# A reordered router chain, another order of the last weight transfers, and a final sum built in PSUM

## The chip, the cores and the metric

The kernel runs on one core of one Trainium2 chip. The metric is the time of one execution in device microseconds. Three executions of the kernel before gave 555.58, 555.96 and 564.75 us, a median of 555.96 us. The profile is of a fourth one, which took 561.13 us, 559.2 us of it between its first and last instruction. TensorE multiplies, VectorE (DVE), ScalarE (ACT) and GpSimd (POOL) work elementwise, and SyncE (SP) here only issues DMAs.

## The reference

One layer over 256 tokens of width 1024: adaLN and RMSNorm, two sparse-attention mixers in parallel, a gated merge and an output projection, then a mixture of experts, then a last RMSNorm. The change touches what follows the mixers:

```python
h = rms_norm(x, g_norm2[l]) * (1.0 + sc2) + sh2
lg = hf @ w_router_group + b_router_group            # 4 groups, the best one is taken
le = hf @ w_router_expert + b_router_expert          # 8 experts in each group
top_p, top_i = lax.top_k(jax.nn.softmax(le_g, axis=-1), EXPERT_TOPK)    # 2 experts
...
for e in range(N_EXPERTS):                           # 32 experts
    ye = (jax.nn.silu(hf @ w_expert_gate[e]) * (hf @ w_expert_up[e])) @ w_expert_down[e]
    out = out + comb[:, e:e + 1] * ye
x = x + gt2 * out
return rms_norm(x, g_final)
```

Each expert has a gate and an up matrix of 1024x256 and a down matrix of 256x1024, 1 MB (1,048,576 bytes) each in fp32: 96 of them for the layer.

## The kernel before, in words

All 32 experts' weights are streamed from HBM. Tokens are first sorted to experts. The router's logits (L1939) go to VectorE, which finds the group and the two experts (L1395 to L1451) and leaves a 0/1 table `sel`. TensorE counts with it (bank `pos`, L1965 to L1971), which gives each token a place in its expert's block. VectorE builds `pick` (L1481), a 0/1 matrix by which TensorE gathers the tokens of a block of experts (L1985) from `x1hi` and `x1lo`, the two fp32r halves of the normed rows `x1n`; ScalarE and VectorE copy the gathered tiles out as `xgT` (L941, L1515). VectorE also ranks the experts by their number of tokens (`ranking`, `ranked`, L1487 to L1509), TensorE moving the tables by small products (`turn_table` L1993, `put_in_places` L2000 to L2002). The ranking yields `order`: SP needs it for the numbers of experts 6 and up, while experts 0 to 5 are fixed.

The experts are computed in ten units: units 0 to 3 of two experts with 64 places each, units 4 to 9 of four experts with 32. One unit is, on TensorE: gate and up as one product of 512 columns for each of 8 row tiles (`gate_up`, L2016), the transposes of pick for the way back (L2067, L2071), the scatter of the unit before (L2043), the gather of the block to come, the transpose of the activations (L2081), and `down` (L2029). Around it ScalarE and VectorE make silu, its product with up (`act_rows`, L1553), the weighted result `y` in fp32r halves (L1571, L962, L1576) and add the scattered rows to `x1` (L1525). After unit 9 all four scatters are added, VectorE reads the count that says whether a further round is needed, branches, and the last norm runs over `x1` (L973 to L986, L1591 to L1599).

What sets the order: each engine's program is written out by hand, with semaphores between. SP's queue issues a transfer when its slot is free. There are six slots for gate and up pairs and four for downs. The pair of expert i+6 waits for the `gate_up` of the unit of expert i, the down of i+4 for its `down` (`stream`). The ten pieces that come first (six pairs, four downs) are issued while the mixer still runs, the pair of expert 5 last, since its slot `fifth` lies over `x1n` and waits for `x1lo`. Of the 96 matrices 16 are loaded so, and 80 go through `stream`.

## Time and profile before

| | before |
|---|---|
| median of three executions | 555.96 us |
| the profiled execution | 561.13 us, span 559.2 us |
| TensorE, VectorE, ScalarE, GpSimd busy | 446.4, 258.9, 165.2, 113.7 us |
| read from HBM | 159.47 MB, 287 GB/s over the span |
| chain that ended last | PE 59%, DMA 20%, DVE 14% |

The page cuts the span into 40 slices of 14 us. From slice 25 to slice 37 the row of moved bytes stands between 380 and 425 GB/s; the two slices before these hold the part between router and first unit, the last two the end. A timeline lists instructions by start, the chain of waits lists what the end waited for, and a table of stretches gives, for a piece of the span, each engine's busy time, TensorE's granted clock (1.00 is 2.4 GHz, 0.50 is 1.2 GHz), the busy share of the DMA engines and the bytes moved. An fp32 product counts as two matmul rows, an fp32r one as one.

### The profile page before, as it was taken

What the parts mean: (1) busy time and instruction counts of PE and PEld (TensorE: products, weight loads), DVE (VectorE), ACT (ScalarE), POOL (GpSimd) and SP (SyncE); (2) the same over time, 40 slices, a digit from 0 to 9 for tenths busy, and PEclk for the clock granted to TensorE, in tenths of its full rate; (3) what the DMA queues carried; (4) which work ended last, traced back from release to release, by engine and by line L of the source; (5) the groups of instructions that cost most, each with busy time, mean ns of one, the idle gap of its engine ahead of it and who ended that gap; (6) DMA issues with size and microseconds to landing.
All of it is one profiled execution on the core that took longest, in us unless ns stands there. A gap on an engine that the chain in (4) does not pass through costs nothing.

```text
span 559.2 us, 8513 instructions
## 1 busy us (share of the span) xinstructions
PE 446.4 (80%) x3399; PEld 308.1 (55%) x3399; DVE 258.9 (46%) x618; ACT 165.2 (30%) x313; POOL 113.7 (20%) x44
## 2 busy tenths in 40 slices
PE   2659999999799885997996999999493847575771
PEld 0339999869689564896894655544241413212130
DVE  2250602357738839859728335645423221312154
ACT  4044544632846255533332111111110100100013
POOL 3018975633330005306603000000000000000000
PEclk9859999999899997998996789999988878777696
DMA  8989965529357985644699149999999999999902
GB/s 293 406 223 350 278 207 167 153 76 343 110 204 257 359 310 172 207 151 159 228 397 335 50 168 425 414 401 401 406 422 425 421 423 420 424 422 421 380 39 79
DMA packets 52991, 161.14 MB, mean 288 GB/s; under 512 B 5737, under 2 KB 31442, under 8 KB 40658
## 3 DMA queue, kind: packets, MB, share of 16 engines
q1 hardware_dynamic: 52096, 158.91, 74.8%
q10 hardware_dynamic: 786, 1.60, 0.8%
q8 instruction: 29, 0.48, 0.4%
q14 instruction: 16, 0.13, 0.1%
q0 software_dynamic: 64, 0.02, 0.0%
HBM read 159.47 MB, written 1.05 MB: 287 GB/s over the span
## 4 chain that ended last, share of the span: by engine, by line
PE 59%; DMA 20%; DVE 14%; ACT 2%; issue 2%; SPq 2%; DVEq 0%; ACTq 0%
PE bank L1657 20%; PE bank L2016 15%; DMA extra<-in_w_expert_up_dram 7%; DMA ring<-in_w_expert_up_dram 6%; DMA ring<-in_w_ada_dram 4%; DMA fifth<-in_w_expert_up_dram 3%; PE bank L2029 3%; PE bank L1918 3%; PE bank L1985 2%; PE bank L1628 2%; PE bank L2043 2%; PE bank L1757 1%; DVE stats L1220 1%; SPq L594 1%; DVE probs L1216 1%
## 5 line engine op out<-in xcount | busy, mean ns | idle before, releaser
L511 POOL TENSOR_TENSOR ring_lo<-ring,whi 128x2048 fp32r<-128x2048 f32 x22 | 101.4, 4621 | 157.8 <-ACT whi L736 157.8
L2016 PE MATMUL bank<-ring,xgT 128*32 128x512 f32 (+1 forms) x336 | 81.6, 687 | 23.5 <-DMA ring<-in_w_expert_up_dram 10.3
L2016 PEld LDWEIGHTS bank<-ring,xgT 128*32 128x32 f32 (+1 forms) x336 | 23.6, 131 | 79.7 <-issue 79.7
L2029 PE MATMUL bank<-ring,aT 128*32 128x512 f32 (+1 forms) x64 | 37.1, 734 | 25.5 <-DMA more<-in_w_expert_down_dram 24.6
L2016 PE MATMUL bank<-extra,xgT 128*32 128x512 f32 (+1 forms) x96 | 51.6, 700 | 0.0
L736 ACT ACTIVATE whi<-ring 128x2048 fp32r<-128x2048 f32 (+1 forms) x25 | 46.2, 1861 | 5.3 <-DMA ring<-in_w_in_dram 5.3
L1657 PE MATMUL bank<-whi,hThi 128*128 128x256 f32 (+1 forms) x144 | 41.6, 289 | 5.5 <-DVE ring_lo L1110 5.5
L1657 PE MATMUL bank<-ring_lo,hThi 128*128 128x256 f32 (+1 forms) x144 | 41.4, 288 | 0.0
L1657 PE MATMUL bank<-whi,hTlo 128*128 128x256 f32 (+1 forms) x144 | 41.4, 288 | 0.0
L2016 PE MATMUL bank<-fifth,xgT 128*32 128x512 f32 (+1 forms) x80 | 41.2, 675 | 0.0
L1551 DVE SCALAR_TENSOR_TENSOR thg<-thg,bank 128x256 f32<-128x256 f32 x10 | 4.2, 421 | 78.0 <-ACT thg L956 78.0
L1571 DVE SCALAR_TENSOR_TENSOR y<-bank,yw,gt2bc 128x512 f32<-128x512 f32 x20 | 15.0, 751 | 52.9 <-PE bank L2029 52.9
L962 ACT ACTIVATE yhi<-y 128x512 fp32r<-128x512 f32 x20 | 12.6, 630 | 89.4 <-DVE y L1571 89.4
L2029 PE MATMUL bank<-more,aT 128*32 128x512 f32 (+1 forms) x128 | 37.2, 735 | 0.0
L2029 PE MATMUL bank<-extra,aT 128*32 128x512 f32 (+1 forms) x64 | 37.1, 735 | 0.0
L1657 PE MATMUL bank<-hThi,whi 128*128 128x256 f32 x128 | 36.8, 287 | 0.0
L1657 PE MATMUL bank<-hTlo,whi 128*128 128x256 f32 x128 | 36.2, 283 | 0.0
L1657 PE MATMUL bank<-hThi,ring_lo 128*128 128x256 f32 x128 | 36.2, 283 | 0.0
L1628 PE MATMUL bank<-ring,condB 128*32 128x256 f32 x384 | 26.3, 422 | 10.8 <-DMA ring<-in_w_ada_dram 5.8
L2029 PEld LDWEIGHTS bank<-ring,aT 128*32 128x32 f32 (+1 forms) x64 | 8.1, 138 | 47.0 <-issue 45.8
L1657 PEld LDWEIGHTS bank<-whi,hThi 128*128 128x128 f32 x144 | 28.6, 198 | 5.8 <-issue 5.8
L956 ACT ACTIVATE thg<-bank 128x256 f32<-128x256 f32 x10 | 3.8, 384 | 92.2 <-PE bank L2016 92.2
(356 smaller groups left out, 1061.5 us busy)
## 6 DMA issues: line engine op xcount, KB each, us to landing
ring<-in_w_ada_dram SPq DMA_DIRECT2D x24, 1024.0 KB, 9.3
ring<-in_w_expert_gate_dram SPq DMA_DIRECT2D x21, 1024.0 KB, 11.4
ring<-in_w_expert_up_dram SPq DMA_DIRECT2D x21, 1024.0 KB, 14.3
ring<-in_w_in_dram SPq DMA_DIRECT2D x16, 1024.0 KB, 9.4
more<-in_w_expert_down_dram SPq DMA_DIRECT2D x16, 1024.0 KB, 16.2
ring<-in_w_expert_down_dram SPq DMA_DIRECT2D x8, 1024.0 KB, 12.3
extra<-in_w_expert_down_dram SPq DMA_DIRECT2D x8, 1024.0 KB, 13.9
extra<-in_w_expert_gate_dram SPq DMA_DIRECT2D x6, 1024.0 KB, 13.2
```

The lines of the kernel that those rows point to most:

```text
L511: eng.tensor_tensor(lo[:, w], chunk(kind, n)[:, w], hi[:, w].bitcast(F32), ALU.subtract).then_inc(wlo_pool if by_pool(kind, n) else wlo_dv ...
L594: sp.dma_start(pair_slot(i)[:, q, :], w[number].rearrange("o (p k) n -> p (o k n)", p=P)).then_inc(pair_landed[i % DOUBLES], 16)
L736: act.activation(split_part(kind, n)[0][:, w], chunk(kind, n)[:, w], ACT.Copy).then_inc(whi_ready, 1)
L962: act.activation(yhi[:, s], y[:, s], ACT.Copy).then_inc(yhi_ready, 1)
L1571: dve.scalar_tensor_tensor(y[:, s], bank[4 + n][:, :], yw[pb][:, 0:1], gt2bc[:, s], ALU.mult, ALU.mult).then_inc(y_ready, 1)
L1628: ins = pe.matmul(b[32 * q:32 * q + 32, 0:CH], condB[:, k, :], w[:, k % 2, q * CH:(q + 1) * CH], start=(k == 0), stop=(k == KD - 1), tile_ ...
L1657: ins = pe.matmul(dst, stationary(k)[u], moving(k)[v], start=(k == 0 and j == 0), stop=(k == KD - 1 and j == 2))
L1918: ins = pe.matmul(b[:, n * S:(n + 1) * S], w[u][:, i, (t % 4) * P:(t % 4) * P + P], o[v][:, i, :], start=(i == 0 and j == 0), stop=(i == P ...
L1985: ins = pe.matmul(bank[half][:, j * 256:(j + 1) * 256], src[:, m, k * P:(k + 1) * P], pick[d % 2][:, m, :], start=(n == 0), stop=(n == 3))
L2016: ins = pe.matmul(bank[2 + pb][rows_of, :], xgT[d % 2][:, k, pb * P + j * width:pb * P + (j + 1) * width], pair_slot(first + j)[:, :, k * ...
L2029: ins = pe.matmul(bank[4 + half][rows_of, :], aT[:, t, rows_of], down_slot(first + j)[:, t, half * 512:half * 512 + 512], start=(t == 0), ...
L2043: ins = pe.matmul(bank[6 + n % 2][:, :], putT[b][:, m * P:(m + 1) * P], y[:, half * 512:half * 512 + 512], start=(q == 0), stop=(q == 1))
```

## The change

In three places. **Router to first unit:** `x1n` is gone. ScalarE writes `x1hi` from `x1` with the norm's factor, a half of the tokens at a time, VectorE writes `x1lo` in one pass for each half (`low_rows`), and GpSimd's subtraction goes. `sel` is made before the experts' weights `comb`. The counts for the ranking get a bank of their own, so that `pick` waits for two small products alone; the slots count from 1 (iota with base 1), which saves a subtraction. Three of six filler products (`stay_warm`) go. The first gather fills four banks side by side, with the last half of `x1lo` last; the ranking and the placing of the tables run between the gathers, ahead of unit 0. **Transfers:** the pair of expert 5 no longer waits for `x1lo`. Unit 0 multiplies gate first and up after, and SP sends the gates of experts 6 and 7 after the first. The downs of experts 24 to 27 are issued behind the pairs of 30 and 31, the last four downs then, without a wait, into the slots of pairs 2 and 3, those of experts 30 and 31 in two halves of columns. **Finish:** after unit 8's activations `x1` is copied by fp32 products with the identity into four banks, `down` of unit 8 follows `gate_up` of unit 9, and the weighted rows of units 8 and 9 are added in fp32 straight into these banks; ScalarE squares them from there as they are ready, VectorE multiplies by the gain, and the two halves of the output leave from two queues. The branch for further rounds comes behind all this, its count is read before unit 8's `down`.

```diff
@@ SP: stream and last_downs @@
+                def last_downs():
...
+                    for half in range(2):
+                        for i, number in zip(range(TAIL_FIRST + 2, EXPERTS), numbers_of):
...
+                            sp.dma_start(down_slot(i)[:, :, half * 512:half * 512 + 512], w[:, :, half * 512:half * 512 + 512]).then_inc(
+                                tail_landed[half], 16)
...
+                        if u == 0:
+                            sp.wait_ge(gate_first, r + 1)
+                            for i, number in zip(nexts, numbers_of):
+                                gate_and_up(i, number, parts=(0,))
+                        sp.wait_ge(gu_done, r * UNITS_IN + u + 1)
...
+                        if u == TAIL - 1:
+                            continue
+                        if u == TAIL:
+                            first, n, _ = MOE[u - 1]
...
+                    last_downs()
@@ VectorE: low rows, picks, the last units @@
-                do(dve.tensor_scalar(to0, from0, tiny[:, 4:5], None, ALU.mult))
-                dve.tensor_scalar(to1, from1, tiny[:, 5:6], None, ALU.mult).then_inc(x1n_ready, 1)
...
+                    dve.scalar_tensor_tensor(by_blocks(x1lo, m), by_rows(x1, m), tiny[:, 4 + m:5 + m], by_blocks(x1hi, m).bitcast(F32),
+                                             ALU.mult, ALU.subtract).then_inc(lo_ready, 1)
...
+                    if source is table:
+                        low_rows(1)
+                        ranking()
+                        dve.wait_ge(comb_ready, 1)
...
+                        count = dve.value_load(mosti[0:1, 0:1], min_val=0, max_val=2 * S)
...
+                    weighted(TAIL, y)
+                    weighted(TAIL + 1, y_last)
...
+                    for n in range(3):
+                        gain(n)
@@ TensorE: gathers, gate_up of unit 0, the finish @@
+                def first_gathers():
+
+                    pe.wait_ge(pick_ready, 1)
+                    for n, (src, ready, m) in enumerate((s, w, m) for s, w in ((x1hi, hi_ready), (x1lo, lo_ready)) for m in range(M)):
+                        pe.wait_ge(ready, m + 1)
+                        for k in range(4):
+                            ins = pe.matmul(gathered(k, True), src[:, m, k * P:(k + 1) * P], pick[0][:, m, :], start=(n == 0), stop=(n == 3))
...
+                    parts = (slice(0, 1), slice(1, 2)) if u == 0 else (slice(0, 2),)
...
+                def start_finals(r):
+
+                    pe.wait_ge(sc_drained, 4 * (r + 1) * TAIL)
+                    for m, half in FINALS:
+                        pe.matmul(final_bank(m, half)[:, :], ident[:, :], half_row(x1, m, half), start=True, stop=False)
...
+                        first_gathers()
                         turn_table()
-                        drained(pe, "pos")
+                        gather(0, 2, r)
+                        put_in_places()
+                        gather(0, 3, r)
+                        drained(pe, "counts")
...
-                    for m in range(M):
-                        scatter((r + 1) * UNITS_IN - 1, 1, m)
...
+                        if u == TAIL:
+                            start_finals(r)
...
+                    down(TAIL, r)
+                    add_finals(TAIL, y, r)
+                    pe.wait_ge(aT_ready, (r + 1) * UNITS_IN)
+                    down(TAIL + 1, r)
+                    add_finals(TAIL + 1, y_last, r)
```

TensorE from `sel` to unit 0, before (L1957 are filler products, L1993 turns the table):

```order
L1965 MATMUL bank2<-sel_174,tri_52 128x64 [waits act_drained,sel_ready]
L1966 MATMUL bank2<-sel_174,ones_51 128x32
L1967 MATMUL bank2<-sel_174,ones_51 128x32
L1968 MATMUL bank2<-sel_174,ones_51 128x32
L1971 MATMUL bank2<-ones_51,sel_174 32x1 x4
L1957 MATMUL bank7<-gt2bc_147,ident_50 128x512 x2
L1985 MATMUL bank0<-pick0_155,x1hi_150 128x256 [waits pick_ready,lo_ready,hi_ready]
...
L1985 MATMUL bank0<-pick0_155,x1hi_150 128x256 [waits xgT_act,pick_ready]
...
L1993 MATMUL bank6<-ident_50,table_175 64x128 [waits key_ready]
L2016 MATMUL bank2<-ring_49,xgT0_153 64x512 [waits pair_landed1,xgT_act,pair_landed0,dve_drained]
```

and after the change:

```order
L2047 MATMUL bank2<-sel_176,tri_52 128x64 [waits act_drained,sel_ready]
L2048 MATMUL bank2<-sel_176,ones_51 128x32
L2050 MATMUL bank3<-sel_176,ones_51 128x32 [waits dve_drained]
...
L2054 MATMUL bank3<-ones_51,sel_176 32x1 x4
L2065 MATMUL bank0<-pick0_155,x1hi_150 128x256 [waits hi_ready,pick_ready]
L2065 MATMUL bank4<-pick0_155,x1hi_150 128x256
...
L2065 MATMUL bank0<-pick0_155,x1lo_151 128x256 [waits lo_ready]
L2086 MATMUL bank6<-ident_50,table_177 64x128 [waits dve_drained,comb_ready]
L2077 MATMUL bank0<-pick0_155,x1hi_150 128x256 [waits xgT_act,pick_ready]
L2093 MATMUL bank7<-places_183,tableT_182 128x64 [waits places_ready]
```

Two filler products between counts and gather are gone, and two small products instead of eight stand ahead of the wait of `pick`; the table is turned and put in its places (L2093) among the gathers.

VectorE behind the choice of experts, before (L1457 makes the slots, L1487 starts the ranking, L1502 and L1503 end it):

```order
L1449 TENSOR_TENSOR table_175<-r4_170,r8_171 128x2x32 [waits dve_step]
L1451 TENSOR_TENSOR sel_174<-r4_170,r8_171 128x64
L1457 SCALAR_TENSOR_TENSOR table_175<-bank2,sel_174 128x2x32 [waits sel_ready,product_done]
...
L1481 TENSOR_TENSOR pick0_155<-iota_slot_53,table_175 128x512 [waits dve_drained,key_ready]
L1483 TENSOR_TENSOR pickw0_157<-pick0_155,table_175 128x512 [waits pick_ready]
L1515 TENSOR_SCALAR xgT0_153<-bank1,modP_69 128x256 [waits xg_done]
...
L1487 TENSOR_SCALAR ahead_182<-keys_183,key_col_186 64x32
...
L1502 COPY placed_176<-bank7 128x128 [waits placed_done]
L1503 CAST order_177<-bank7 32x32
```

and after:

```order
L1489 TENSOR_TENSOR r8_173<-r8_173 128x16
L1491 TENSOR_TENSOR sel_176<-r4_172,r8_173 128x64 [waits dve_step]
L1495 TENSOR_REDUCE r1_175<-r4_172 128x2 [waits rt_exp]
...
L1510 TENSOR_TENSOR table_177<-r4_172,r8_173 128x2x32 [waits dve_step]
L1515 SCALAR_TENSOR_TENSOR table_177<-bank2,sel_176 128x2x32 [waits sel_ready,product_done]
L1533 TENSOR_TENSOR pick0_155<-iota_slot_53,table_177 128x512 [waits dve_drained]
L1445 SCALAR_TENSOR_TENSOR x1lo_151<-x1_70,tiny_66,x1hi_150 128x128x8 [waits hi_ready]
L1545 TENSOR_TENSOR keys_185<-bank3,rank_row_54 64x32 [waits product_done]
...
L1560 COPY tableT_182<-bank6 64x256 [waits table_turned]
L1539 TENSOR_TENSOR pickw0_157<-pick0_155,table_177 128x512 [waits pick_ready,comb_ready]
```

`sel` has moved ahead of the wait for ScalarE's exponentials (L1495), `x1lo` is now VectorE's, and the ranking stands between `pick` and `pickw`.

SP's last transfers, before (the pairs of experts 30 and 31, then the last four downs):

```order
L594 DMA ring_49<-in_w_expert_gate_dram 128x2048
...
L594 DMA extra_145<-in_w_expert_gate_dram 128x2048
...
L598 DMA ring_49<-in_w_expert_down_dram 128x2048
L598 DMA extra_145<-in_w_expert_down_dram 128x2048
L598 DMA more1_190<-in_w_expert_down_dram 128x2048
L598 DMA more0_189<-in_w_expert_down_dram 128x2048
```

and after:

```order
L627 DMA ring_49<-in_w_expert_gate_dram 128x2048
...
L627 DMA extra_145<-in_w_expert_gate_dram 128x2048
...
L631 DMA ring_49<-in_w_expert_down_dram 128x2048
...
L654 DMA ring_49<-in_w_expert_down_dram 128x2048
...
L654 DMA ring_49<-in_w_expert_down_dram 128x2048
...
L660 DMA ring_49<-in_w_expert_down_dram 128x2x512
L686 DMA out_0_dram<-result_rows_148 128x1024 [waits rows_ready]
```

The downs of experts 24 to 27 (L631) now stand behind the last pairs, and the last four (L654, and L660 in halves of 512 columns) follow without a wait for a `down`.

## Rows read from the trace of the kernel before

**Rows 1.** The profile's page, moved bytes (GB/s) in the 40 slices of the span.

```profile
GB/s 293 406 223 350 278 207 167 153 76 343 110 204 257 359 310 172 207 151 159 228 397 335 50 168 425 414 401 401 406 422 425 421 423 420 424 422 421 380 39 79
```

**Rows 2.** Stretches: length; each engine's busy time and instructions; clock; DMA share; GB/s.

```profile
309.00:313.00 4.00, 4.00 (x8) 1.93 (x8) 1.99 (x7) 0.00 (x0) 0.00 (x0) 0.50 0.03 12
...
318.00:326.00 8.00, 8.00 (x42) 2.89 (x39) 2.38 (x9) 0.38 (x1) 0.00 (x0) 1.00 0.01 2
...
328.00:329.00 1.00, 1.00 (x7) 1.00 (x8) 1.00 (x2) 0.00 (x0) 0.00 (x0) 0.79 0.00 0
...
329.00:330.00 1.00, 0.92 (x5) 0.62 (x5) 0.92 (x3) 0.35 (x1) 0.00 (x0) 0.50 0.98 131
...
420.00:490.00 70.00, 43.21 (x288) 17.90 (x288) 18.86 (x35) 5.96 (x11) 0.00 (x0) 0.83 1.01 422
...
524.00:530.00 6.00, 5.99 (x32) 1.64 (x36) 0.00 (x0) 0.00 (x0) 0.00 (x0) 0.50 0.99 415
```

**Rows 3.** Timeline of SP's queue: start, length, line, issue (in us).

```profile
302.94 0.44 SPq L594 DMA_DIRECT2D fifth<-in_w_expert_up_dram  x1
...
328.33 0.36 SPq L594 DMA_DIRECT2D ring<-in_w_expert_gate_dram  x1
...
504.07 0.33 SPq L594 DMA_DIRECT2D ring<-in_w_expert_gate_dram  x1
```

**Rows 4.** Chain of waits, router to third unit: start, length, engine, tile, line.

```profile
298.60 3.98 DVE r L1406
...
309.00 3.71 PE bank L1957 x4
...
312.71 4.10 PE bank L1985 x24
...
318.25 7.02 PE bank L2016 x32
...
332.09 3.58 PE bank L2029 x16
...
335.68 6.87 PE bank L2016 x32
...
351.15 6.87 PE bank L2016 x32
```

**Rows 5.** Timeline of VectorE and GpSimd between router and first unit.

```profile
293.45 1.36 DVE L1388 TENSOR_SCALAR x1n<-x,tiny 128x1024 f32<-128x1024 f32 x1 [0.27 <-ACT tiny L706]
...
298.04 4.51 POOL L691 TENSOR_TENSOR x1lo<-x1n,x1hi 128x2048 fp32r<-128x2048 f32 x1 [23.70 <-ACT x1hi L929]
...
306.50 0.22 DVE L1451 TENSOR_TENSOR sel<-r,r 128x64 f32<-128x64 f32 x1
...
309.70 0.69 DVE L1481 TENSOR_TENSOR pick<-iota_slot,table 128x512 fp32r<-128x512 f32 x1
...
329.03 0.61 DVE L1553 TENSOR_TENSOR act_rows<-bank,thg 128x256 f32<-128x256 f32 x1
```

**Rows 6.** Chain of waits, expert units 4 to 9 and the end.

```profile
391.10 13.87 DMA ring<-in_w_expert_up_dram
...
494.43 9.48 PE bank L2016 x64
...
505.49 18.39 DMA extra<-in_w_expert_up_dram
...
524.01 10.04 PE bank L2016 x64
...
548.15 2.81 issue
...
554.13 1.15 ACT x1n L980
```

**Rows 7.** Instructions on tile gt2bc, 295 to 314 us: min, median, max ns.

```profile
L1957 PE MATMUL bank<-gt2bc,ident x12: 592/1061/1219, 296.2 to 311.7; 128*128 128x512 f32 x12
```

**Rows 8.** Chain of waits, a 256-column product in four column tiles.

```profile
180.14 3.63 PE bank L1628 x64
```

362 lines of the change are left out of this document (212 added, 150 removed).

## The prediction

> **What bounds the kernel now.** I read the slices first. From slice 25 on the kernel moves 380 to 425 GB/s, and just before it there are two slices of 50 and 168 [rows 1]. The expert part is bound by its weights, so the question is when that stream starts again after the pause, whether it stays fed, and what follows its last piece. In the stretches the transfer engines are at a share of 0.03 from 309 to 313 us and of 0.01 from 318 to 326; in the middle of the units they are at 1.01 and 422 GB/s [rows 2]. SP's queue tells why: the last piece issued beforehand leaves at 302.94, and the next at 328.33 [rows 3]. That one needs the experts' order, which comes out behind unit 0's gate and up.
>
> The chain of waits lies over the pause: a VectorE step of 3.98 us, fillers of 3.71, gathers of 4.10, `gate_up` of unit 0 from 318.25 for 7.02, its `down` at 332.09, and unit 1 at 335.68 [rows 4]. From 391.10 on the chain alternates between a transfer and a `gate_up`: here weights are the bound. Its last such pair is the up of expert 31, issued at 505.49, and `gate_up` of unit 9 at 524.01 [rows 6]. I call 504.07, the issue of the last pairs [rows 3], time I. The span ends at 559.2, which is I + 55.1.
>
> **Router to pick.** (1) `sel` is written at 306.72 [rows 5]. The step of 3.98 us works on 16 elements a partition, where `sel` itself with 64 takes 0.22, and it lies under GpSimd's 4.51 us subtraction [rows 4, 5]. That subtraction goes, and 3.8 us with it. (2) Some 1.6 us of VectorE's weight arithmetic move behind `sel` (from 304.6, two short steps of it kept). (3) Before the routes stood two passes of 1.36 us [rows 5]; now one x1hi half on ScalarE and one x1lo half on VectorE stand one behind the other. Neither is in the trace; by length they lie between 1.15 (ScalarE, contiguous [rows 6]) and 1.36 (the same strides [rows 5]). I take 1.36 for each, the row with the same strides, with which the routes start 0.2 us late. Together `sel` comes at 301.5. (4) `pick` ended 3.67 us after `sel` (309.70 + 0.69 − 306.72) [rows 5]; it now waits for two small products, beside which the weight arithmetic runs, and ends 2.7 us after: at 304.2, 6.2 us earlier.
>
> **Pick to unit 0.** Before, the gathers began only at 312.71, behind the fillers, and took 5.5 us to unit 0 at 318.25, the first 24 products in 4.10 [rows 4], most of them at the clock of 0.50 that the stretch before shows [rows 2]. The 16 of the first gather at that pace, 0.21 us each, cost 3.4. Then come turning the table, two gathers of eight, the small products of placing, and twice a wait for ScalarE or VectorE to copy out: I put 3.0 for the products (16 of 0.12 at the fast clock, 1.1 for the small ones) and 2.0 for the waits, which are estimates; unit 0 starts at 304.2 + 8.4 = 312.6. The bounds are 6.3 us (fast clock throughout, unit 0 at 310.5) and 12 (every step in a row). The order is then ready before unit 0 begins, and no longer bounds SP.
>
> **Unit 0 and the restart.** Two products of 256 columns take the place of one of 512. A four-tile product of 256 columns took 3.63 us for 64 instructions, 0.227 for each group of four [rows 8]; 32 such steps are 7.3 us against 7.02. The first half ends at 316.2, when SP sends two gates, instead of 328.33: 12.1 earlier. Afterwards the ranking is no longer in unit 0's middle. It took 6.8 us (325.27 to 332.09), of which the last 3.1 from `act_rows` on stay [rows 4, 5]; with the two steps ahead of these I take 3.5, bounds 2.8 and 5.0 (what a later unit's middle takes: 15.47 − 6.87 − 3.58 [rows 4]). `gate_up` of unit 1 is at 312.6 + 7.3 + 3.5 + 3.6 = 327.0, 8.7 earlier.
>
> **The stream to unit 5.** Units 1 to 3 take 15.47 us each on TensorE, more than their six transfers of 1.05 MB at 422 GB/s (14.9), so they pace SP. `gate_up` of unit 4 ends at 327.0 + 46.4 + 7.0 = 380.4, and the pairs 14 and 15, issued then, land 11 us on: 391.5. Seen from the transfers: 28 pieces between 328.33 and the landing at 404.97 [rows 3, 6] make 2.70 us a piece with the first delay in them; 316.2 + 28 × 2.70 = 391.9. The two ways agree, and I take 392.5 for 405: **12.5 us** earlier. The bounds are 7 and 16. From there to I the same pieces follow under the same waits and nothing is given back. The pair of expert 5, issued earlier, only ends its transfers sooner and is worth nothing by itself.
>
> **The last transfers.** Before, 10 us of downs (four pieces) lay queued at I. Now nothing does: the pieces of unit 8 were landed by 494.43, those of 28 and 29 ten us later, and I comes 9.6 us after 494.43 [rows 3, 6]. So the queue runs dry at I, for as long as a new issue needs. The stretch after 328.33 has no bytes until 329 and 131 GB/s in the next us [rows 2]: I take 1 us. The Trainium skill (DMA: Bandwidth & Descriptors, Anatomy of one DMA) puts a fixed 2.0 us on a transfer, most of it after the last byte; by that, the pairs would be usable 1 us later and the sum 1 us less. The trace does not separate first byte and receipt. The pairs land at I + 11 (before: I + 19.8), the next four downs at I + 21, the last halves at I + 31.
>
> **The finish.** `gate_up` of unit 9 took 10.04 us, its first 6 at the low clock [rows 2, 6]: I + 21. Silu and transposes, 2.1: I + 23.1. Then TensorE reads the count. No row shows this alone; it lies between nothing and the 2.81 us of issue that VectorE's read, branch and drain took [rows 6]; I take 1.3. Down of unit 8, 3.6: I + 28.0. Four fp32 products of 512 columns: the fastest row is 0.59 us, and two rows make a product, stepping 0.85 at the fast clock and 1.7 at the slow one [rows 7]: 3.4 us, I + 31.4. Down of unit 9, 3.5 (its halves have landed): I + 34.9. Four more products, 3.4: I + 38.3. Square and read-out 0.85; sum, reciprocal, root and a scaling of 1.15, 1.9; from there to the end of the span as before (554.13 + 1.15 to 559.2) 3.9 [rows 6]. That is **I + 45.0** for I + 55.1, the 1 us of above in it: 10.1 less. The bounds are 13 less (unit 9 at the fast clock, the last halves then the bound) and 3 less (all of the chain at the slow clock, or late halves). Copying `x1` into the banks (3.4 us) lies in TensorE's wait for the last pairs; uncovered it would cost that. GpSimd and SP have nothing behind their last waits.
>
> **Sum.** 12.5 + 10.1 = 22.6 us from a span of 559.2, to 536.6; with the 1.9 around it that execution would take 538.5. It lay 5.2 us above the median of 555.96, which becomes 533.4.
>
> **The rivals.** *The first unit stays at the slow clock (0.20).* Three of six fillers go, and the gathers now have gaps. Before, the clock was 0.50 until the gathers were half done and 1.00 in unit 0 [rows 2]. If it stays low through unit 0, `gate_up` takes 14 us, gates leave 3.5 us later and unit 1 starts 7 later: front gain 12.5 − 6.5 = 6, time 540. For it: the gaps. Against it: TensorE is busy from 304 on. The Trainium skill (TensorE: Matmul & The Clock Gate, Part 1: The HAM clock gate) has the low clock as the default state, which activity releases and idling brings back; by that rule taking fillers out is the wrong way. The trace agrees that products after a pause run at 0.50 [rows 2].
>
> *The finish gives back its gain (0.11).* The last halves come in pieces of 2 KB a row; were they and the fp32 products at the slow clock late by 7 us, the time would be 540.
>
> *Both, or the stream has a bound of its own (0.06).* If 2.70 us a piece grew, or SP's reads of the order held the stream back, 8 us would be left: 548, within 2%.
>
> *Slower (0.02).* The clock does not rise before unit 4. Four units with 13.5 us of products at 1.00 each need 13.5 more, 54 in all, less the 22.6: 587. It decides from two units on. Against it: unit 9's 10.04 us fit 6 at 0.50, which the stretch shows, and the rest at 1.00 [rows 2, 6], so the clock rises within a unit.
>
> **How the numbers follow.** The forecast has 0.58, with a range of its own of 528 to 538, and 0.03 is for a gain beyond it. Taking both rivals at 540 in, with 3 us for their own bounds, gives 527 to 543 for 8 in 10. A change of 2% is 11.1 us, the least that I'd tell from none. Faster by that is all up to 544.8: 0.91; within 0.07; slower 0.02.
>
> **What would show it.** `sel` at 301 to 302 and no VectorE step of 4 us; unit 0 at 311 to 314; SP's gates near 316; unit 5 near 392; one dent in the moved bytes at I; about 45 us from I to the end. It is wrong if the clock is 0.50 in unit 0, if the transfers are not the bound between units 5 and 8, or if TensorE stands idle behind the last halves.

## The result, and the profile after

The changed kernel took 544.87 us in the median of four executions (544.05 to 547.7). The ratio to the kernel before is 0.974, interval [0.970, 0.978]: faster. A fourth timed execution of the kernel before, 560.18 us, moved its median from 555.96 to 558.07. In four later sets of runs the kernel before had medians of 559.7 to 561.3 us over 11 to 13 executions each, and the changed kernel, run again in the first of them, 543.64 us, ratio 0.969 [0.965, 0.973]. The forecast was 533.4 with a range of 527 to 543: the sign was right, the size was not.

The profiled execution of the changed kernel took 544.5 us, span 542.8. The page's row of moved bytes (GB/s in 40 slices of 13.6 us), the answer to [rows 1]:

```profile
GB/s 291 410 225 352 317 157 189 199 80 228 190 148 330 277 330 207 309 2 165 304 223 400 265 196 357 396 414 386 411 422 424 422 423 420 425 420 328 426 327 82
```

The pause ahead of the experts is shallower (265 and 196 where 50 and 168 stood). There is one new dent, 328, at I, which the forecast had, and two smaller ones, 357 and 386, in units 0 to 4, which it had not. Its stretches (length, busy time of each engine, clock, DMA share, GB/s), for [rows 2]:

```profile
320.00:382.00 62.00, 62.00 (x364) 30.05 (x359) 32.46 (x61) 11.05 (x21) 0.00 (x0) 1.00 0.97 393
382.00:396.00 14.00, 7.75 (x58) 4.42 (x56) 7.54 (x14) 2.28 (x4) 0.00 (x0) 0.96 1.01 414
396.00:492.00 96.00, 66.91 (x428) 27.26 (x432) 25.19 (x47) 8.00 (x15) 0.00 (x0) 0.81 1.01 422
492.00:496.00 4.00, 4.00 (x37) 1.97 (x30) 0.81 (x2) 0.38 (x1) 0.00 (x0) 1.00 0.42 154
```

SP's queue (start, length, line), for [rows 3]: the first gates of `stream`, and the last pairs, which is time I.

```profile
317.84 0.36 SPq L627 DMA_DIRECT2D ring<-in_w_expert_gate_dram  x1
...
494.88 0.33 SPq L627 DMA_DIRECT2D ring<-in_w_expert_gate_dram  x1
```

The timeline of ScalarE and VectorE behind the mixer, for [rows 5], and the chain of waits, for [rows 4, 6]:

```profile
290.95 0.69 DVE L1430 TENSOR_TENSOR x<-bank,gt1bc 128x512 f32<-128x512 f32 x1 [4.78 <-PE bank L1739]
...
294.67 3.86 ACT L984 ACTIVATE x1hi<-x,tiny 128x1024 fp32r<-128x1024 f32 x2
...
296.86 1.99 DVE L1445 SCALAR_TENSOR_TENSOR x1lo<-x,tiny,x1hi 128x1024 fp32r<-128x1024 f32 x1 [2.81 <-ACT x1hi L984]
...
303.39 0.22 DVE L1491 TENSOR_TENSOR sel<-r,r 128x64 f32<-128x64 f32 x1
```

```profile
305.31 0.70 DVE pick L1533
306.05 3.37 PE bank L2065 x14
...
314.03 7.06 PE bank L2111 x64
...
374.08 7.05 PE bank L2111 x64
...
383.09 13.33 DMA ring<-in_w_expert_up_dram
396.55 9.59 PE bank L2111 x64
...
485.91 8.80 PE bank L2111 x64
...
509.91 18.78 DMA ring<-in_w_expert_down_dram
528.73 1.92 PE bank L2128 x16
530.66 3.65 PE bank L2144 x8
...
535.68 1.15 ACT result_rows L1031
```

The step of 3.98 us on VectorE is gone. Unit 0 begins at 314.03 (318.25 before), unit 4 ends at 381.13 (389.14), unit 5 begins at 396.55 (405.10), I is 494.88 (504.07), and the end is I + 47.9 (I + 55.1).

The mixer ahead of all this is the same code, yet its end lies up to 5.8 us apart in the profiles (2.4 us in the two of the changed kernel). So I count every kernel's stages from one mark M, the start of VectorE's last step from the mixer's bank into `x1` (the L1430 row above; 290.08 in the profile of before). The table has all runs in this form, from their profiles. "Unit 0" is the start of its `gate_up`, "unit 4 done" the end of its. The ratio is that of the timed runs to the kernel before on the same chip.

| kernel | M | unit 0 | unit 4 done | unit 5 | I | end | I to end | ratio |
|---|---|---|---|---|---|---|---|---|
| before, first profile | 290.1 | 28.2 | 99.1 | 115.0 | 214.0 | 269.1 | 55.1 | |
| before, again | 288.2 | 28.4 | 98.3 | 113.5 | 212.9 | 267.0 | 54.1 | 0.996 |
| *forecast* | 290.1 | 22.5 | 90.3 | 102.4 | 201.5 | 246.5 | 45.0 | |
| changed, first profile | 291.0 | 23.1 | 90.2 | 105.6 | 203.9 | 251.9 | 47.9 | 0.974 |
| changed, again | 288.6 | 23.6 | 90.7 | 105.1 | 203.7 | 251.4 | 47.8 | 0.969 |
| front alone | 290.0 | 23.7 | 90.8 | 106.7 | 206.3 | 261.3 | 55.0 | 0.986 |
| unit 0 in one product | 288.4 | 23.7 | 90.7 | 105.3 | 203.6 | 251.4 | 47.8 | 0.975 |
| strided reads | 290.8 | 23.2 | 90.2 | 105.1 | 204.6 | 254.4 | 49.8 | 0.974 |
| no stride | 288.1 | 20.1 | 87.2 | 101.7 | 201.2 | 249.0 | 47.8 | 0.971 |
| strided weight loads | 291.4 | 24.0 | 98.6 | 112.1 | 210.9 | 259.0 | 48.1 | 0.987 |
| one down ahead | 288.4 | 23.6 | 90.6 | 106.0 | 206.0 | 253.5 | 47.6 | 0.973 |
| fillers | 288.5 | 23.5 | 90.6 | 106.5 | 206.2 | 253.9 | 47.6 | 0.973 |
| pair of both | 289.9 | 23.8 | 90.9 | 105.8 | 204.0 | 253.1 | 49.1 | 0.970 |
| SP reads early | 293.1 | 23.7 | 90.8 | 105.1 | 206.2 | 253.7 | 47.6 | 0.974 |
| last wait on ScalarE | 292.7 | 23.0 | 90.1 | 105.7 | 204.6 | 254.3 | 49.7 | 0.975 |
| four edits | 293.4 | 23.5 | 90.6 | 105.2 | 205.8 | 253.1 | 47.2 | 0.973 |
| stores on one queue | 293.9 | 23.5 | 90.6 | 105.7 | 206.2 | 253.3 | 47.1 | 0.976 |
| no branch | 293.8 | 22.2 | 89.3 | 103.8 | 203.2 | 249.9 | 46.7 | 0.971 |

Up to "unit 4 done" the kernels with an unchanged front agree within 0.8 us, except the one without branches, whose unit 0 came 1 us sooner (see the part on strides). At unit 5 they scatter by 1.6 us and at I by 2.7 us; the stage between is bound by transfers. The intervals of the ratios are 0.3 to 0.6% wide to each side (2 to 3 us), so differences below that are read from stages, never from the ratio. Most kernels have one profile, so a difference at unit 5 or I counts only beyond this scatter.

### The profile page after: what moved, and what is told of

It is laid out like the page before. It is cut to its first block, busy times and chain, and to the rows that moved or that the text cites. A ratio compares the mean times of both kernels' runs of the same rounds, so it can differ in the third digit from the quotient of the medians.

```text
span 542.8 us, 8569 instructions
## 1 busy us (share of the span) xinstructions
PE 442.2 (81%) x3433; PEld 308.5 (57%) x3433; DVE 249.6 (46%) x606; ACT 165.1 (30%) x314; POOL 108.8 (20%) x43
## 4 chain that ended last, share of the span: by engine, by line
PE 57%; DMA 20%; DVE 12%; SPq 4%; ACT 3%; issue 2%; ACTq 0%; DVEq 0%
PE bank L1739 21%; PE bank L2111 13%; DMA ring<-in_w_expert_up_dram 6%; DMA ring<-in_w_ada_dram 4%; DMA ring<-in_w_expert_down_dram 3%; DMA extra<-in_w_expert_up_dram 3%; DMA fifth<-in_w_expert_up_dram 3%; PE bank L2000 3%; PE bank L2128 3%; DVE probs L1292 2%; PE bank L1710 2%; PE bank L2077 2%; PE bank L1839 1%; SPq L627 1%; PE bank L2158 1%
## 5 line engine op out<-in xcount | busy, mean ns | idle before, releaser
L2111 PE MATMUL bank<-ring,xgT 128*32 128x512 f32 (+2 forms) x352 | 81.1, 658 | 23.1 <-DMA ring<-in_w_expert_up_dram 10.6
L2111 PEld LDWEIGHTS bank<-ring,xgT 128*32 128x32 f32 (+1 forms) x352 | 26.3, 129 | 76.3 <-issue 74.0
L2111 PE MATMUL bank<-extra,xgT 128*32 128x512 f32 (+2 forms) x112 | 51.2, 619 | 0.0
L2128 PE MATMUL bank<-ring,aT 128*32 128x512 f32 (+1 forms) x88 | 35.7, 676 | 18.0 <-DMA more<-in_w_expert_down_dram 17.1
L1638 DVE SCALAR_TENSOR_TENSOR y<-bank,yw,gt2bc 128x512 f32<-128x512 f32 x18 | 13.5, 751 | 41.2 <-PE bank L2128 41.2
L2128 PE MATMUL bank<-more,aT 128*32 128x512 f32 (+1 forms) x112 | 32.0, 722 | 0.0
L2128 PE MATMUL bank<-extra,aT 128*32 128x512 f32 (+1 forms) x56 | 31.9, 723 | 0.0
L1018 ACT ACTIVATE yhi<-y 128x512 fp32r<-128x512 f32 x16 | 10.1, 630 | 62.6 <-DVE y L1638 62.6
```

The costliest lines, as they stand in the source:

```text
L1018: act.activation(yhi[:, s], y[:, s], ACT.Copy).then_inc(yhi_ready, 1)
L1638: dve.scalar_tensor_tensor(to[:, s], bank[4 + n][:, :], yw[u % 2][:, 0:1], gt2bc[:, s], ALU.mult, ALU.mult).then_inc(y_ready, 1)
L2111: ins = pe.matmul(bank[2 + pb][rows_of, part.start * FF:part.stop * FF], xgT[d % 2][:, k, pb * P + j * width:pb * P + (j + 1) * width], pa ...
L2128: ins = pe.matmul(bank[4 + half][rows_of, :], aT[u % 2][:, t, rows_of], down_slot(first + j)[:, t, half * 512:half * 512 + 512], start=(t ...
```

## The experiments

### Where the profile of before stood

The kernel before, unchanged. 

> The kernel before, unchanged. My theory of the forecast's starting point: the profiled execution that the sum was made against was 5.2 us above its kernel's median, and some of what the sum took as time to be saved was that execution's own. Then another profile of the same kernel lies nearer 556 us and its stages are shorter at one place: end of gate_up 9 at about 500 instead of 504, or the first gate_up at 321 instead of 325. Rival: the extra 5 us is the same in every profile (the profile's own cost, spread over all stages), then gate_up 5 again starts at 405 and gate_up 9 ends at 504, within 1 us.

Measured: 559.07 us in the median of ten, profiled at 557.0. Against the first profile M came 1.9 us earlier, M to I took 1.1 less and I to the end 1.0 less, so no single stage holds the 5 us, and neither the theory nor its rival came true. The kernel before ran at medians of 559.7 to 561.3 in the four later sets. The first profile, 561.13, was an ordinary execution. It was the median of three, 555.96, that lay low.

The changed kernel, unchanged. 

> The changed kernel, unchanged, beside the others on the same chip. Expected 543 to 546 us, ratio to the kernel before 0.97 to 0.98; unit 5 at 396.5, gate_up 9's end at 515.7, the span's end 47.9 us after the last pair is in, each within 1 us of the first profile. If one of these stages moves by 3 us or more, the accounting by stages is not good to better than that.

Measured: 543.64 us, ratio 0.969. From M its stages repeat within 0.6 us. In absolute time unit 5, I and the end moved by 2.6 to 2.9 us, 2.4 of them the mixer's, so the expectation of 1 us missed.

### Front and finish apart

`TAIL` set behind the last unit, `last_downs`, `start_finals` and `add_finals` taken out, the old last norm put back; the edit is long, its core is

```diff
-TAIL = UNITS_IN - 2
+TAIL = UNITS_IN
...
-                    for u, (first, n, _) in enumerate(MOE[:-1]):
+                    for u, (first, n, _) in enumerate(MOE):
...
-                    last_downs()
```

> The front of the change alone (router to first unit, unit 0 in two products, pairs 6 and 7 sent in two parts); the order of the last transfers and the finish are those of the kernel before. My theory: front and finish add up, so this takes the front's share. By the first pair of profiles unit 5 starts 8.6 us earlier and the last pair is in 9.2 us earlier, and behind it the old 55 us follow: 9 us faster than before, some 547 to 549 us where before is 556 to 558. Rival, the front's gain is given back where the stream bounds units 5 to 8, or the profile of before overstated it by its 5 us: 3 to 5 us faster. Forecast on record for this part: 12.5 us.

Measured: ratio 0.986 [0.981, 0.992], 552.86 us, where before took 561.33 and the changed kernel 543.64 on that chip: 8.5 us for the front, 9.2 for the rest. That these two make up the whole is arithmetic, since the rest had no run of its own; what shows that the parts leave each other alone are the stages. I to the end takes 55.0 us, the old value, and M to unit 4's end 90.8, the new one. Counted from M the end comes 5.8 to 7.8 us earlier than in the two profiles of before, between my 9 and the rival's 3 to 5. So the rival in its full size is out, but some 1 to 3 us of the 9 may be scatter or given back by I.

### Are the early gates worth anything?

```diff
-                    parts = (slice(0, 1), slice(1, 2)) if u == 0 else (slice(0, 2),)
+                    parts = (slice(0, 2),)
...
-                        if u == 0:
-                            sp.wait_ge(gate_first, r + 1)
-                            for i, number in zip(nexts, numbers_of):
-                                gate_and_up(i, number, parts=(0,))
```

> The changed kernel with unit 0's gate_up in one product, so the parts of pairs 6 and 7 both leave at its end (321 us) and not the gates at 317.8. My theory: the transfers bound units 5 to 8 from the first pieces sent, so all later landings come 1 to 3 us later, unit 5 starts at 398 to 399 and the kernel is 1 to 3 us slower than the changed one. Rival: the queue still holds its downs 8 and 9 and pairs at 318 and does not run dry before 321, so nothing changes (within 0.5 us).

Here my theory fell. It had unit 5 later by 1.4 us or more. SP's first piece leaves 3.3 us later than in the changed kernel run beside it, and unit 5 begins at the same time. Of the changed kernel (second run), SP's first piece and a stretch from there to unit 4's end, then the stretch and the transfer that unit 5 waits for:

```profile
316.00 0.36 SPq L627 DMA_DIRECT2D ring<-in_w_expert_gate_dram  x1
```

```profile
318.00:380.00 62.00, 62.00 (x363) 30.07 (x360) 32.31 (x61) 11.04 (x21) 0.00 (x0) 1.00 0.99 400
```

```profile
380.00:382.00 2.00, 2.00 (x13) 1.79 (x13) 1.97 (x6) 0.01 (x1) 0.00 (x0) 1.00 0.78 250
```

```profile
381.25 12.30 DMA ring<-in_w_expert_up_dram
393.69 9.32 PE bank L2111 x64
```

The same of the kernel with one product:

```profile
319.29 0.36 SPq L627 DMA_DIRECT2D ring<-in_w_expert_gate_dram  x1
```

```profile
322.00:380.00 58.00, 58.00 (x329) 26.79 (x329) 30.66 (x56) 9.64 (x18) 0.00 (x0) 1.00 1.01 421
```

```profile
380.00:382.00 2.00, 2.00 (x14) 1.73 (x12) 1.99 (x5) 0.18 (x1) 0.00 (x0) 1.00 1.02 340
```

```profile
381.07 12.46 DMA ring<-in_w_expert_up_dram
393.67 9.31 PE bank L2107 x64
```

With the early gates the stream runs at a mean of 400 GB/s over 62 us (24.8 MB), without them at 421 over 58 (24.4 MB). The pieces are released by TensorE's units, so what starts sooner only leaves holes later: from 332 to 340 us the bytes move at 296 GB/s with the early gates and at 419 without. In both, the bytes dip behind 380: the queue has caught up when unit 4 ends, and what unit 5 waits for is issued only then. The early start has nothing left to give at unit 5. The rival's outcome came true, but not its reason: without the early gates next to no bytes move from 306 to 320 us (1 GB/s), so the queue had run dry. The timed runs don't decide between the two: four of each gave medians of 546.85 (541.47 to 548.81) and 543.64 us, which would fit the theory too, and the intervals of their ratios overlap. The other early transfer, the pair of expert 5, had no run of its own, so that it is worth nothing by itself is not shown.

### What a stride costs, and how far a gain in front reaches

`x1hi` and `x1lo` are written in strides of 128 elements. Turned round, contiguous writes and strided reads:

```diff
-            return t[:, m, :].rearrange("p (q k) -> p q k", k=KD)
+            return t[:, m, :].rearrange("p (q k) -> p k q", k=KD)
...
-            return t[:, m, :].rearrange("p (k q) -> p q k", k=KD)
+            return t[:, m, :].rearrange("p (k q) -> p k q", k=KD)
```

> The changed kernel with the two passes for x1hi and x1lo turned the other way: each writes its 1024 elements a partition in a row and reads x1 in strides of 8 elements, where the change reads in a row and writes in strides of 128. My theory: the strided writes make 1.93 us (ScalarE, a half of the tokens) and 2.0 us (VectorE) out of the 1.1 to 1.4 that I had put into the sum; turned, they take 1.0 to 1.4, the routes and sel come 1.5 us earlier, unit 0 starts 1 to 1.6 us earlier and the end with it. Rival: the strides cost the same on the reading side, or the time is the engine's own for fp32r; then both stay at 1.9 to 2.0 and nothing moves.

The rival held. Timeline of this kernel (3.86 and 1.99 in the changed one):

```profile
294.52 4.23 ACT L984 ACTIVATE x1hi<-x,tiny 128x1024 fp32r<-128x1024 f32 x2
...
296.82 2.10 DVE L1445 SCALAR_TENSOR_TENSOR x1lo<-x,tiny,x1hi 128x1024 fp32r<-128x1024 f32 x1 [2.92 <-ACT x1hi L984]
```

Then no stride on either side:

```diff
-            return t[:, m, :].rearrange("p (k q) -> p q k", k=KD)
+            return t[:, m, :].rearrange("p (q k) -> p q k", k=KD)
```

> The changed kernel, but x1hi and x1lo are written and read in a row, without any stride; the columns then stand in another order than the gathers assume, so this leaves out the reordering of the columns. It measures the price of the stride, which sits on one side or the other in every correct form. Theory A: the stride alone makes the passes long; without it ScalarE takes 1.0 us a half and VectorE 1.1 to 1.2, sel comes 1.7 us earlier relative to the end of the mixer, and unit 0, unit 5 and the end follow by as much. Theory B: the passes are long by their own form (two fp32 inputs, fp32r output), VectorE's stays at 2.0 and at most 1 us of ScalarE's goes. If the passes do get shorter and unit 5 doesn't come earlier by as much, the front is not bound by TensorE's path as I now hold.

Theory A held for the passes and for `sel`, which came 1.6 us earlier from M. Timeline of this kernel, which leaves the reordering of the columns out:

```profile
291.86 2.18 ACT L984 ACTIVATE x1hi<-x,tiny 128x1024 fp32r<-128x1024 f32 x2
...
293.13 1.28 DVE L1445 SCALAR_TENSOR_TENSOR x1lo<-x,tiny,x1hi 128x1024 fp32r<-128x1024 f32 x1 [1.90 <-ACT x1hi L984]
```

A pass of 1024 elements a partition costs 1.09 us flat on ScalarE and 1.93 strided; on VectorE 1.28 and 1.99. Unit 0 begins 3.5 us earlier from M than in the changed kernel's second run, unit 4 ends 3.6 earlier, unit 5 begins 3.5 earlier, and I and the end come 2.5 earlier, which at I is no more than the scatter.

The theory had 1.7 us for all of these, and most of the surplus is not the stride's. From the end of `pick` to the end of the first gather this kernel takes 2.01 us at a granted clock of 1.00, the changed kernel 3.43 us at 0.50 in both its profiles. The kernel without branches has the strides and also the clock of 1.00 there, and takes 2.54 us. So of the 1.4 us some 0.9 are the clock and 0.5 the shorter pass for `x1lo`, and about 2 us of the 3.5 are the stride's, an estimate from these three kernels. The last 0.6 us lie in the next gather, 1.18 us here and 1.74 in the changed kernel's second run, where the clock was still 0.66 on the mean (1.18 in its first run). The clock of the first gather also explains the early unit 0 of the kernel without branches. Of the 14 profiles with this front and flat weight loads, the first gather has 1.00 in these two and 0.50 to 0.55 in the other twelve. What decides it was not found.

Can TensorE take the stride instead? The tiles stay flat, and the gathers load their weights in strides of 8:

```diff
+        def part_of(t, m, k):
+
+            return t[:, m, :].rearrange("p (q k) -> p k q", k=KD)[:, k, :]
...
-                            ins = pe.matmul(bank[half][:, j * 256:(j + 1) * 256], src[:, m, k * P:(k + 1) * P],
+                            ins = pe.matmul(bank[half][:, j * 256:(j + 1) * 256], part_of(src, m, k),
```

> The changed kernel with x1hi and x1lo kept flat, as in the run without strides, but the gathers now read the right columns: TensorE loads their weights in strides of 8 elements. The computation is the reference's again. Theory: the load of a strided block costs TensorE nothing on its path (a load overlaps the product before it), so all of the flat run's gain stays: x1hi in 1.1 us a half, x1lo in 1.3, unit 0 3.0 us earlier after the end of the mixer (20.1 us for 23.1), I 2.5 us earlier and the end with it: 2 to 3 us faster than the changed kernel. Rival: strided loads take twice as long or more and each of the five gathers of a block pays for it; on TensorE's path in units 0 to 4 that gives back 1 to 3 us, and the end is where it was or later.

The rival held, and by more than it said: ratio 0.987 [0.982, 0.992]. TensorE's weight loads between 300 and 400 us, by form (count | busy us, mean ns), of the changed kernel and then of this one:

```profile
L2077 PEld LDWEIGHTS bank<-pick,x1hi 128*128 128x128 f32 x48 | 8.1, 201 | 1.2 <-issue 0.8
```

```profile
L2081 PEld LDWEIGHTS bank<-pick,x1hi 128*128 128x128 f32 x48 | 13.7, 332 | 0.9 <-issue 0.7
```

A load takes 0.33 us instead of 0.20, and a gather of eight products 1.8 to 2.0 us in units 1 to 3 for 0.95, which is 0.11 to 0.13 us more for each product. What the load grew by stands in full on TensorE's path. With two gathers a unit, unit 4 ends 7.8 us later than in the changed kernel's second run, unit 5 begins 6.9 later, and I 7.2 and the end 7.6 later.

Together: no stride −3.6, one product 0, strided loads +7.8 at unit 4's end, and −3.5, +0.2, +6.9 at unit 5. The first and the last are beyond the scatter of 1.6 us. The time passes almost one for one through TensorE's units 0 to 4, whatever the first transfer does.

### The end: an empty queue, a slow clock, or both

```diff
-                        if u == TAIL - 1:
-                            continue
...
+                        if u == TAIL - 1:
+                            nexts = nexts[:1]
+                        if u == TAIL:
+                            nexts = nexts[1:]
```

> The changed kernel, but the down of expert 24 is issued as before the change, behind the down of unit 7, so that one 1 MB piece lies queued when the last pairs are sent (I); the other three follow behind the pairs. My theory: the transfers stop for 2.5 to 3 us at I because the queue is empty; with one piece (2.5 us) queued they don't, the last halves land 2 to 2.5 us earlier (I + 31.5 for I + 33.8), and as TensorE waits for them only 1 us in all, the end comes 1 us earlier, or up to 2 if the last pairs come no later. Rival: the pairs land later by the piece ahead of them (I + 13.5 or more), TensorE is then the bound, and the end stays or comes 1 us later.

The transfers end at about I + 30 instead of I + 32, and TensorE no longer waits for the last halves. But `gate_up` of unit 9 starts at I + 13.5 (I + 12.3 in the changed kernel), and I to the end is 47.6 for 47.9. The rival held.

```diff
                             start_finals(r)
+                            for _ in range(7):
+                                pe.matmul(bank[4][:, :], ident[:, :], half_row(x1, 0, 0), start=True, stop=True)
```

> The changed kernel with seven filler products of 128x512 fp32 (0.59 us each at the fast clock) on TensorE after x1's copies, in the 4.2 us in which it waits for the last pairs. Theory: gate_up of unit 9 takes 8.4 to 10.0 us because its first products run at a clock of 0.50 after the pause, where unit 4's took 7.05 at 1.00; with the pause filled it takes 7.1 to 7.5, but TensorE then waits longer for the last halves (they land at I + 33.8, and it waited 1 us for them): of the 2 to 3 us gained most is given back, and the end is 0 to 1 us earlier. Rival: the halves are not a bound, and the end comes 2 to 3 us earlier. Third: the fillers change nothing in the clock and delay gate_up by 0 to 0.5 us.

I mis-sized the filler: an fp32 product of 512 columns takes two rows, stepping 0.43 us, so seven took 6.17 us and overshot the pause by 1.7 us (`gate_up` of unit 9 began at I + 14.1).

```profile
502.62 6.17 PE L2210 MATMUL bank<-x,ident 128*128 128x512 f32 x14
```

Behind them `gate_up` ran at the fast clock (rows of 0.59 us, where its first rows take 1.06 in the changed kernel). It came out even: I to the end is 47.6. TensorE then waited 0.7 us for the last halves. Both edits, with six fillers:

> One down queued ahead of the last pairs, as in the run on that, and six fillers ahead of unit 9's gate_up. A filler took 0.87 us, not 0.59 (14 rows in 6.17 us), so six are 5.1 us for a pause that was 5.4 with the down ahead. Theory: neither edit alone moved the end, since each freed one of two bounds that lie 1 us apart (TensorE's chain, the landing of the last downs); together they do. gate_up of unit 9 takes 7.1 to 7.3 us from I + 13.5, down of unit 9 starts at I + 30.5 to 31.5, and the end is at I + 45.5 to 46.5 for I + 47.8: 1.5 to 2 us earlier. Rival: fillers and landing miss each other by as much as is gained, or TensorE's other waits take it up; then I + 47.3 or later.

```profile
495.36 13.08 DMA extra<-in_w_expert_up_dram
508.58 7.11 PE bank L2113 x64
...
518.32 5.34 PE bank L2130 x32
```

`gate_up` of unit 9 is down to 7.11 us, but the pairs landed at I + 14.5, and `down` of unit 8 took 5.34 us instead of 3.64. I to the end is 49.1: the expectation failed. The 5.3 us comes and goes. Four of the 14 profiles with the new finish show it (strided reads, last wait on ScalarE, the pair, the four edits), and the front alone has 5.4 us in its `down` of unit 9; the other ten, both of the changed kernel among them, have 3.6 to 3.7. With the last wait on ScalarE, the stretch around it is

```profile
522.00:527.00 5.00, 4.74 (x30) 1.59 (x32) 0.84 (x2) 0.00 (x0) 0.00 (x0) 0.66 1.01 388
```

and in the changed kernel's second run

```profile
516.00:519.00 3.00, 3.00 (x32) 0.94 (x24) 0.75 (x1) 0.00 (x0) 0.00 (x0) 1.00 0.98 404
```

So the granted clock falls to 0.50 for a part of it in some profiles, after the pause of some 2 us in which ScalarE and VectorE make the activations. That costs 1.7 us. The kernels with the strided reads and with the last wait on ScalarE have the changed kernel's code in this stage. What decides whether it falls was not found.

### The last leg

From the end of the last scaling to the end of the span the changed kernel takes 5.9 us, the kernel before 3.9. Seven other kernels with the new finish, in which nothing of this leg was touched, take 5.8 to 6.0; the front alone, with the old finish, takes 3.9.

SP's read of the count ahead of its wait for the result: 

> The changed kernel with SP's reading of the count moved from behind its last store to ahead of its wait for the result's rows. The end of the span lay 6.0 us behind the last scaling, where 3.9 was forecast. Theory: the longer leg is the two stores of 512 KB that start at the same moment and land after 3.8 and 4.4 us (2.7 and 3.5 before), so this edit brings nothing (within 0.5 us in the profile's last leg). Rival: SP's read of the count, its wait and its branch behind the store stand on the path; then the last leg is 5 us or less and the end up to 1.5 us earlier.

Measured 5.6 us: 0.3 less, near the theory.

The last wait moved:

```diff
-                g.wait_ge(stored, 16 * M)
...
+                act.wait_ge(stored, 16 * M)
```

> The changed kernel with the last wait, for both stores to have landed, put back from GpSimd to ScalarE, behind its branch. In the changed kernel the stores' last bytes move 2.4 us before the span's end, in the kernel before 1.0 us. Theory: GpSimd's wait and end cost 1.4 us; the last leg (from the last scaling's end) falls from 5.9 to 4.4 us or so and the end comes 1.0 to 1.6 us earlier. Rival: the leg is the stores' own (1 MB at 400 GB/s, both started at the same moment, and their receipts); then it stays at 5.7 to 6.0.

Measured 5.9 us: the theory fell, GpSimd's wait costs nothing. All four edits in one kernel: 

> The edits of the pair (one down ahead, six fillers), the last wait on ScalarE and SP's early reading of the count, in one kernel. Theory: 1.5 to 2 us from the pair, 1.0 to 1.6 from the wait, 0.3 from SP, which add up: the end at I + 44 to 45, some 3 to 4 us less than the changed kernel, ratio to the kernel before 0.963 to 0.970. Rival: only the last wait counts, 1 to 1.5 us, ratio 0.970 to 0.973.

Measured: I to the end 47.2, last leg 5.6, `down` of unit 8 again 5.32 us; ratio 0.973 [0.968, 0.977]. The theory failed. The rival's ratio came out, but not for its reason, since the last wait costs nothing. The kernel is not better than the changed one. Without the 1.7 us of the slow clock I to the end would be 45.5, an estimate, within reach of the forecast 44 to 45; no profile shows it.

Both stores from ScalarE: 

> The changed kernel with both stores of the result on ScalarE's queue, as before the change; SP issues none. From the last scaling's end to the span's end the changed kernel takes 5.9 us and the kernel before 3.9, and moving the last wait left the 5.9. Theory: two stores of 512 KB on two queues end later than one behind the other, or SP's late store and read hold the end; with one queue the leg falls to 4.0 to 4.8 us. Rival: the branch that stands behind the finish is the cost; then the leg stays at 5.6 to 6.2.

Measured 5.3 us: 0.6 less, half of what the theory asked, and more than the rival allowed.

No branches for further rounds: 

> The changed kernel without the branch and the code for further rounds on SP, ScalarE, VectorE and TensorE; it leaves out what a heavier load on one expert would need, which these inputs don't. Theory: the branch behind the finish, taken when the work is done, costs 1.5 us of the last leg; without it the leg falls from 5.9 to 4.4 us or less. Rival: the leg is the stores' own, and it stays within 0.3 us.

Measured 4.6 us: 1.3 less, near the theory. The count is still read in this kernel, so it is the branch itself that goes. The last stretches of the changed kernel (span 542.8) and of this one (543.7):

```profile
539.80:540.80 1.00, 0.00 (x0) 0.00 (x0) 0.00 (x0) 0.00 (x0) 0.00 (x0) 0.50 0.57 213
540.80:541.80 1.00, 0.00 (x0) 0.00 (x0) 0.00 (x0) 0.00 (x0) 0.00 (x0) 0.50 0.00 0
541.80:542.80 1.00, 0.00 (x0) 0.00 (x0) 0.00 (x0) 0.00 (x0) 0.00 (x0) 0.50 0.00 0
```

```profile
541.70:542.70 1.00, 0.00 (x0) 0.00 (x0) 0.00 (x0) 0.00 (x0) 0.00 (x0) 0.50 0.87 336
542.70:543.70 1.00, 0.00 (x0) 0.00 (x0) 0.00 (x0) 0.00 (x0) 0.00 (x0) 0.50 0.00 0
```

Without the branches bytes still move up to 1.1 us before the end; in the changed kernel (213 GB/s in the first stretch, nothing in two whole stretches behind it) the last ones move 2.4 us before it.

## Why the prediction was right or wrong

**Where the time was measured from: 5.5 us.** The failed step is "it lay 5.2 us above the median of 555.96, which becomes 533.4". I subtracted the 22.6 us from an execution of 561.13 and then carried the difference to a median of 555.96 from three executions. The profiled executions, 561.13 and 544.5, differ by 16.6 us. So of the 11.5 us between 533.4 and 544.87, 6.0 are errors of the sum and 5.5 are this step. The 46 executions of the kernel before that later ran beside the others have medians of 559.7 to 561.3. The prediction named the 5.2 us and kept no room for them in the range.

**Router to unit 4: right in sum.** Forecast from M: unit 0 at 22.5, unit 4's end at 90.3. Measured: 23.1 to 23.6 and 90.2 to 90.7. Inside it one term was mis-sized: the passes for `x1hi` and `x1lo`, taken at 1.36 us "by the same strides", took 1.93 and 1.99, and `sel` came 1.2 us later from M than forecast. VectorE's pass reads two tensors where the row I used reads one, but whether that makes the difference was not separated. `sel` to pick took 2.4 us (2.7 forecast), pick to unit 0 8.0 and 8.6 us in the two profiles (8.4), the split product 7.06 (7.3), and unit 0's middle 3.0 (3.5); these small errors of the other sign gave it back, which is luck in part. The rival that unit 0 stays at the slow clock is out: 64 products in 7.06 us. The clock was 0.50 in the first gather, which took the forecast 3.4 us, and 1.00 when unit 0 began, so with three fillers fewer it rose no later than before.

**The stream to unit 5: wrong, 3.1 us.** The failed step is "the pairs 14 and 15, issued then, land 11 us on". From unit 4's end to unit 5 it was 14.4 and 15.4 us, 12.1 forecast, and 15.3 and 16.0 before. The 16.0 stood in the rows of the forecast itself (`gate_up` of unit 4 ended at 389.14, and the transfer of [rows 6] landed at 404.97). I had taken 11 us as four pieces of 2.49 us and a restart. In the second run 5.5 MB pass between the issue at 379.46 and the landing at 393.55 (418, 250 and 413 GB/s in the stretches to 380, to 382 and on), of which 4.2 are the pair's own: the downs issued at 372.4, and the pieces issued right behind, share those 14 us, and the dip at 380 adds 0.8. How the other 1.3 MB divide between pieces ahead and behind was not separated. The second way, 28 pieces of 2.70 us from the first gates, agreed with the first only by chance. A price per piece that contains the waits doesn't carry over to another start. It came out at 2.77 us with the early gates and 2.65 without them, for one and the same landing. This is where the expected gain of the early gates went: into holes, since TensorE's units set the pace.

**Unit 5 to I: right, with scatter.** 98.3 and 98.6 us in the two profiles of the changed kernel, 99.0 and 99.4 before, 99.1 forecast. The other kernels with the same code up to I took 98.3 to 101.0 us, so that nothing was given back is shown only to 2 us or so.

**The queue runs dry at I: right in kind, too small.** Forecast 1 us, for the new issue. The stretch from 492 to 496 moved at 154 GB/s instead of 422, which is 2.5 us of transfers lost. With the us behind it, in which bytes still come slowly, it is 3.1 us, and 2.7 in the second run. Only 1.6 of them lie behind I. The other 1.0 to 1.5 lie ahead of it: the pieces of experts 28 and 29 tail off before the next are issued, which the sum put at nothing. The pairs were usable at I + 12.3, not I + 11: four pieces of 2.49 us are 10.0, and 2.3 lie around them. The last halves landed at I + 33.8 instead of I + 31. The prediction also weighed a rule of the Trainium skill (DMA: Bandwidth & Descriptors, Anatomy of one DMA), which fits a fixed 2.0 us, most of it behind the last byte, to transfers issued from GpSimd; these leave SyncE's queue. The trace agrees with its size, 2.3 us. As to its place, 4.2 MB have moved by I + 11.5, so about 1.6 us lie ahead of the full flow and 0.8 behind the last byte, an estimate that takes the pieces as ending in order.

**The finish: 2.9 us too much.** `gate_up` of unit 9 ended at I + 20.8 to 21.1 (I + 21), by luck: it began 1.3 us late and took 8.4 to 8.8 us for 10.04. Reading the count cost next to nothing. `down` of unit 8 ended at I + 27.3 (28.0), the sums at I + 31.0 (31.4), `down` of unit 9 at I + 35.8 (34.9), held 1 us in all by the late halves, and the scaling at I + 42.0 (41.1). The other 2.0 us are the last leg, 5.9 for 3.9. The failed step is "from there to the end of the span as before": it put the branch, moved behind the finish, at nothing. The branch costs 1.3 us there, shown by leaving it out (4.6 us for 5.8 to 6.0 in nine profiles). The stores on two queues cost up to 0.6 us and SP's late read of the count 0.3, where the prediction had nothing behind SP's last wait, each from one run. The branch's 2.81 us ahead of the norm were saved, so half of that came back.

**The rivals.** Of what I gave to 540 us (unit 0 at the slow clock, the finish giving all of its gain back), neither happened. Besides the 5.5 us of the starting point the miss came from three terms with one sign (3.1 us in the stream, 0.9 in the chain of the finish, 2.0 in the last leg), which the range for the likeliest case, 528 to 538, was too narrow to hold. I had set its ends by single bounds of mechanisms and not by what such terms add up to.

## What to carry to other kernels

- Where an engine's steps release the transfers, an earlier first transfer can be worth nothing by itself, as here: look at what is issued last before the piece that is waited for, and count every byte between its issue and its landing, those of other pieces too.
- Work moved behind the last output isn't free, though nothing waits for it: the program ends only when it has run. Cost it like anything else (1.3 us here).
- When the profiled execution lies 1% off a median of three, the forecast is no better than that 1%: widen the range, or measure the gain between profiles.
- Before a gain at a late stage is put down to an edit, look at the clock in the stages between. In the kernel without strides 0.9 us of it was the clock of one gather.

## What the runs showed of the hardware

- A pass of 1024 fp32 elements a partition cost 1.09 us flat and 1.93 to 2.1 us strided on ScalarE, 1.28 and 1.99 to 2.1 us on VectorE (two inputs), within 10% the same whether the write has the stride (128 elements) or the read (8 elements).
- A load of 128x128 fp32r weights took 0.20 us in a row and 0.33 us in strides of 8 elements, and each product of a gather then took 0.11 to 0.13 us longer.
- Where the next pieces were issued only after the queue had run dry, 2.7 to 3.1 us of transfers were lost, 1.6 of them behind the new issue.
- Behind the pause of 2 us between `gate_up` and `down` of the finish the granted clock fell in 4 of 14 profiles, at 1.7 us each. In the first gather, behind small products with gaps, it was 1.00 in 2 of 14 and 0.50 to 0.55 in the others, worth 0.9 us.
- The mixer's part, the same code in all kernels, ended between 288.1 and 293.9 us: most of the scatter of these kernels is made there.
